# Norm squares added in pairs, pool weights folded, a late tile in halves and a new work split, in an 8-core decoder layer

## What was changed

- `norm` can work in pairs: ScalarE writes the squares as f32, VectorE adds two chunks into one bf16 tile (`sqa`), and one matmul sums the pair. The norms listed in `single`, and those of kv, q and memory, stay as they were.
- The pool group's linear map is multiplied into `W_out` once, during the weight preparation: `pool_w`, transposed on the host and scaled by `pool_scale` on VectorE (`pws`), meets the lower half of `W_out` in 8 matmuls (`wov`, k of 4 to 7). The matmuls `pw` and their copies `c_dy`, four of each per own tile, are gone.
- The last pass of the late core's last tile runs as two pieces of 256 tokens (8 and 9), each with its own final norm and output.
- At the start, the weight requests for hidden blocks 1 to 4 have other gates, tile 2 of x waits for the fourth weight block, and the memory tokens wait for the fifth and for tile 2.
- 16 tokens move from the late core to the early core (2608 and 1488).
- The numbers in `ORDER` and the constants with which `Plan` models the early DMA are replaced, and `groups` says for each FFN pass how many hidden blocks one tile takes before the next tile has its turn.

```diff
-FIRST = [(0, 512, 0), (512, 512, 0), (1024, 512, 0), (1536, 512, 0), (2048, 256, 0), (2304, 288, 0)]
-LAST = [(512 * i, 512, 32 if i == 5 else 0) for i in range(8)]
+FIRST = [(0, 512, 0), (512, 512, 0), (1024, 512, 0), (1536, 512, 0), (2048, 256, 0), (2304, 304, 0)]
+LAST = [(512 * i, 512, 48 if i == 5 else 0) for i in range(8)]
 FIRST_TILES = (0, 1, 2, 3, 4, 5)
 LAST_TILES = (5, 6, 7)
+PIECES = {False: {}, True: {8: (7, 0, 256), 9: (7, 256, 512)}}
+LAST_OUT = {False: (0, 1, 2, 3, 4, 5), True: (5, 6, 8, 9)}
...
-                 (1, (5,), ALL, True), (1, (6,), (0, 1, 2), True), (1, (7,), (0, 1, 2), True), (1, (6,), (3,), True), (1, (7,), (3,), True)),
+                 (1, (5,), ALL, True), (1, (6,), (0, 1, 2), True), (1, (7,), (0, 1, 2), True), (1, (6,), (3,), True), (1, (8, 9), (3,), True)),
...
+              single=(('ffn1', 0), ('ffn1', 2), ('ffn1', 4), ('ffn2', 0), ('ffn2', 3), ('fin', 3), ('fin', 4), ('fin', 5), ('mix', 1), ('mix', 2), ('mix', 4), ('mix', 5), ('xat', 4), ('xat', 5)),
+              groups=(5, 1, 1, 2, 1, 2, 1, 1, 1, 3, 1, 2, 2, 1, 1, 2, 1, 2, 2, 3)),
...
+              single=(('ffn1', 0), ('ffn1', 2), ('ffn1', 4), ('ffn1', 6), ('ffn2', 5), ('ffn2', 6), ('fin', 6), ('fin', 8), ('fin', 9), ('mix', 7), ('xat', 6)),
+              groups=(5, 1, 1, 2, 3, 2, 2, 2, 1, 1, 1, 1, 1, 2, 2, 2, 3, 1, 1, 1, 2, 3, 1, 1)),
...
     def ws_jobs(self, t):
 
         return ([("proj", t, i) for i in range(8)] + [("qa", t, 3), ("qr", t, 1, 1), ("rq", t, 1), ("rk", t)]
-                + [("pool", t, g) for g in range(4)] + [("pw", t, g) for g in range(4)] + [("c_dy", t, g) for g in range(4)] + [("wo", t, 7)])
+                + [("pool", t, g) for g in range(4)] + [("wo", t, 7)])
...
     def s_x(self):
-        yield from self.P.until(("d_wgu", 0, 1))
+        yield from self.P.until(("d_wgu", 0, 3))
         for i in range(2):
-            yield self.x_load(2, i, [("d_wgu", 0, 0)])
+            yield self.x_load(2, i, [("d_wgu", 0, 3)])
...
+    def paired(self, n):
+
+        return n[0] not in ("kvn", "qn", "mem") and n not in self.k["single"]
+
     def norm(self, n, nc, src, dst_freed, src_banks=()):
 
         P = self.P
         w = self.norm_width(n) / 512
         yield from P.until(*src)
         b, bf = yield from self.banks.get(self.k["ntail" if src_banks else "norm"])
+        pairs = self.paired(n)
         for c in range(nc):
+            if pairs and c % 2 == 0:
+                yield from self.sq_lock.get()
             sl, sf = yield from self.sq_slots.get()
             yield Job("act", "sq", n + (c,), 0.17 + 0.46 * w, [src[c]], slot=sl, freed=sf, src=src[c])
-            yield Job("pe", "sum", n + (c,), 0.216 * w, [("sq",) + n + (c,)], bank=b, slot=sl, freed=bf if c == 0 else ())
+            if pairs and c % 2 == 0:
+                first = sl
+                continue
+            got = ("sq",) + n + (c,)
+            if pairs:
+                self.sq_lock.put(0)
+                yield Job("dve", "sqa", n + (c,), 0.15 + 0.54 * w, [("sq",) + n + (c - 1,), got], slot=(first, sl))
+                got = ("sqa",) + n + (c,)
+                self.sq_slots.put(sl, got)
+                sl = first
+            yield Job("pe", "sum", n + (c,), 0.216 * w, [got], bank=b, slot=sl, freed=bf if c <= 1 and (pairs or c == 0) else ())
             self.sq_slots.put(sl, ("sum",) + n + (c,))
...
+    def first_gate(self, f):
+
+        return ("x", 0, f) if f < 4 else ("d_wgu", 0, 0)
...
-                yield Job("pool", "d_wgu", (si, f), 0, [("x", 0, 1 + f)] if si == 0 and f < 3 else (), slot=sl, freed=freed, sem="d_wgu%d" % sl, inc=16, size=1 << 20)
+                yield Job("pool", "d_wgu", (si, f), 0, [self.first_gate(f)] if si == 0 and f < 5 else (), slot=sl, freed=freed, sem="d_wgu%d" % sl, inc=16, size=1 << 20)
...
-            group = f1 - f0 if si == 0 else self.k["grp"] if si == max(self.last_step[0, t] for t in self.own) else 1
+            group = self.k["groups"][si]
...
+        for g in range(4):
+            yield Job("dve", "pws", (g,), 0.25, [("d_pw",)])
         for k in range(8):
-            if k < 4:
-                yield Job("pool", "d_wo", (k,), 0, up0, slot=k % 2, freed=[("wov", k - 2, 1)] if k > 1 else (), sem="d_wo%d" % (k % 2),
-                          inc=16, size=524288, near=3.0)
-                for hf in range(2):
-                    yield from P.soon(("d_wo", k), ("d_wvT",))
-                    b, bf = yield from self.banks.get(self.k["prep"])
-                    yield Job("pe", "wov", (k, hf), 0.216, [("d_wo", k), ("d_wvT",)], bank=b, freed=bf)
-                    yield Job("act", "c_wov", (k, hf), 0.60, [("wov", k, hf)] + ([("s_wo", k - 2)] if k > 1 else []), bank=b)
-                    self.banks.put(b, ("c_wov", k, hf))
-                got = [("c_wov", k, 0), ("c_wov", k, 1)]
-            else:
-                yield Job("pool", "d_stg", (k,), 0, (), slot=k % 2, freed=[("s_wo", k - 2)], sem="d_stg%d" % (k % 2), inc=16, size=524288, near=3.0)
-                got = [("d_stg", k)]
-            yield Job("sp", "s_wo", (k,), 0, got, slot=k % 2, sem="s_wo%d" % (k % 2), inc=16, size=262144)
+            yield Job("pool", "d_wo", (k,), 0, up0, slot=k % 2, freed=[("wov", k - 2, 1)] if k > 1 else (), sem="d_wo%d" % (k % 2),
+                      inc=16, size=524288, near=3.0)
+            left = ("d_wvT",) if k < 4 else ("pws", k - 4)
+            for hf in range(2):
+                yield from P.soon(("d_wo", k), left)
+                b, bf = yield from self.banks.get(self.k["prep"])
+                yield Job("pe", "wov", (k, hf), 0.216, [("d_wo", k), left], bank=b, freed=bf)
+                yield Job("act", "c_wov", (k, hf), 0.60, [("wov", k, hf)] + ([("s_wo", k - 2)] if k > 1 else []), bank=b)
+                self.banks.put(b, ("c_wov", k, hf))
+            yield Job("sp", "s_wo", (k,), 0, [("c_wov", k, 0), ("c_wov", k, 1)], slot=k % 2, sem="s_wo%d" % (k % 2), inc=16, size=262144)
...
+        yield Job("sp", "d_mem", (), 0, [("d_wgu", 0, 4), ("x", 2, 1)], inc=16, size=1 << 20)
...
-        b, bf = yield from self.banks.get(self.k["small"])
-        yield Job("pe", "pw", (t, g), 0.216, [("pool", t, g)], bank=b, freed=bf)
-        yield Job("act", "c_dy", (t, g), 0.69, [("pw", t, g)], bank=b)
-        self.banks.put(b, ("c_dy", t, g))
...
-                w.wait_ge(*D[("sq",) + k])
+                pairs = self.paired(k[:-1])
+                w.wait_ge(*D[("sqa" if pairs else "sq",) + k])
                 w.wait_ge(*D["ones",])
                 N = self.norm_width(k[:-1])
                 nc = {"kvn": 1, "qn": 2}.get(k[0], 8)
-                e.matmul(ps[:, b, 0:N], lhsT=self.ONES, rhs=self.SQ[j.slot][:, 0:N], start=k[-1] == 0, stop=k[-1] == nc - 1).then_inc(S["sum"], 1)
+                e.matmul(ps[:, b, 0:N], lhsT=self.ONES, rhs=self.SQH[j.slot][:, 0:N], start=k[-1] == (1 if pairs else 0),
+                         stop=k[-1] == nc - 1).then_inc(S["sum"], 1)
...
+                sq = self.SQ if self.paired(k[:-1]) else self.SQH
+                e.activation(out=sq[j.slot][:, 0:N], in_=src, func=AF.Square).then_inc(S["sq"], 1)
...
+            elif kind == "sqa":
+                w.wait_ge(*D[("sq",) + k[:-1] + (k[-1] - 1,)])
+                w.wait_ge(*D[("sq",) + k])
+                N = self.norm_width(k[:-1])
+                one, two = j.slot
+                e.tensor_tensor(out=self.SQH[one][:, 0:N], in0=self.SQ[one][:, 0:N], in1=self.SQ[two][:, 0:N], op=ALU.add).then_inc(S["sqa"], 1)
...
+            elif kind == "pws":
+                g, = k
+                w.wait_ge(*D["d_sc",])
+                w.wait_ge(*D["d_pw",])
+                cols = slice(g * 128, (g + 1) * 128)
+                e.tensor_scalar(out=self.POOLT[:, cols], in0=self.POOLF[:, cols], scalar1=SC[:, C_PSC + g:C_PSC + g + 1], scalar2=None,
+                                op0=ALU.mult).then_inc(S["pws"], 1)
```

More of the change, by code:

```diff
@@ L55 @@
 ORDER = {
[L56 to L65, removed]
+    False: dict(norm=1, ntail=2, unit=7, down=9, prep=9, proj=3, small=0, sc=9, pv=9, tail=2, out=7, xs=9, xo=3, xsum=8,
+              p_norms=5, p_chain=7, p_attn=5, p_in=7, p_fin=7, p_down=7, p_unit=9, p_prod=5, p_dadd=5,
+              p_keys=3, p_q=5, p_pool=8, p_exp=5, p_acc=6, p_tail=1, p_radd=8, p_xexp=3, four=0, early_out=4,
+              deep=1,
+              single=(('ffn1', 0), ('ffn1', 2), ('ffn1', 4), ('ffn2', 0), ('ffn2', 3), ('fin', 3), ('fin', 4), ('fin', 5), ('mix', 1), ('mix', 2), ('mix', 4), ('mix', 5), ('xat', 4), ('xat', 5)),
+              groups=(5, 1, 1, 2, 1, 2, 1, 1, 1, 3, 1, 2, 2, 1, 1, 2, 1, 2, 2, 3)),
+    True: dict(norm=0, ntail=2, unit=5, down=7, prep=7, proj=4, small=6, sc=0, pv=4, tail=0, out=8, xs=5, xo=5, xsum=8,
+              p_norms=0, p_chain=8, p_attn=4, p_in=1, p_fin=4, p_down=8, p_unit=8, p_prod=2, p_dadd=3,
+              p_keys=1, p_q=2, p_pool=2, p_exp=4, p_acc=4, p_tail=6, p_radd=4, p_xexp=5, four=1, early_out=2,
+              deep=1,
```

(86 more changed lines are left out.)

40 lines of the change are left out of this document (15 added, 25 removed).

## The program it belongs to

```python
h = h + 0.5 * swiglu(rmsnorm(h, ffn1_norm), ...)          # d_ff 2816
z = rmsnorm(h, mix_norm) @ w_in                           # c_q 256 | c_kv 128 | k_rope 64 | z_pool 512
a = mla_group(c_q, c_kv, k_rope, positions, ...)          # 4 heads, causal over all 4096 keys
p = pool_group(z_pool, pool_w, pool_scale)                # y = einsum('bsgc,gcd->bsgd', mean - zg, pool_w) * pool_scale
h = h + concatenate([a, p]) @ w_out
h = h + memory_cross_attention(rmsnorm(h, xattn_norm), rmsnorm(mem, mem_norm), ...)   # 256 memory tokens
h = h + 0.5 * swiglu(rmsnorm(h, ffn2_norm), ...)
out = rmsnorm(h, final_norm)
# rmsnorm(x, g) = x * rsqrt(mean(x * x) + 1e-6) * g
```

## The kernel as it stood

| what | value |
| --- | --- |
| time before, median of 3 | 1798.11 us (1797.15 to 1799.3) |
| span of the profiled execution, core 3 (late) | 1794.7 us |
| spans of the late cores 1, 3, 5, 7 | 1787.8, 1794.7, 1784.3, 1785.9 us |
| spans of the early cores 0, 2, 4, 6 | 1785.0, 1780.8, 1778.9, 1784.4 us |
| PE busy, core 3 | 1737.1 us (97%) |
| VectorE, ScalarE, GpSimd busy, core 3 | 987.2, 766.4, 196.5 us |
| norm-sum matmuls (line 1022), core 3 | 222, busy 71.0 us |
| longest wait of PE: a norm sum for the squares of x, at the start | 14.1 us on core 3 |
| PE waiting for gate and up weights in the first 60 us, core 3 | 4.2 us in 3 waits |
| PE busy in the last 35 us of core 3 (1760 to 1795) | 21.93 us |

### One profiled run, no edit

One profiled execution on the slowest core, in us unless ns is written; L12 is line 12 of the kernel. 1 busy time (PEld: TensorE's weight loads), 2 busy tenths in 40 slices (PEclk: granted clock), 3 DMA queues, 4 the chain that ended last, 5 costly groups with the idle time before them and its releaser, 6 DMA issues.

```text
span 1794.7 us, 27546 instructions; the slowest of 8 cores (1778.9 to 1794.7 us)
## 1 busy us (share of the span) xinstructions
PE 1737.1 (97%) x8266; PEld 777.7 (43%) x8266; DVE 987.2 (55%) x1608; ACT 766.4 (43%) x1371; POOL 196.5 (11%) x375
## 2 busy tenths in 40 slices
PE   5999999999999999999999999999999999999997
PEld 1444544444444444444444444444443344344443
DVE  3473644245644242655677654678768875454445
ACT  4523232143452101462565533457655754433434
POOL 1021211000101010100000000110010001022220
PEclk9999999999999999999999999999999999999999
DMA  9288987634554232334422354654453327698983
GB/s 232 46 158 173 167 179 149 163 51 101 104 155 67 49 58 47 50 64 84 91 43 41 62 112 106 97 88 91 91 80 74 65 63 156 174 150 151 156 134 113
DMA packets 99526, 189.97 MB, mean 106 GB/s; under 512 B 26160, under 2 KB 52144, under 8 KB 98224
## 3 DMA queue, kind: packets, MB, share of 16 engines
q0 software_dynamic: 53424, 117.40, 41.3%
q1 hardware_dynamic: 45952, 70.72, 12.9%
HBM read 286.72 MB, written 18.74 MB: 170 GB/s over the span
## 4 chain that ended last, share of the span: by engine, by line
PE 86%; DMA 8%; DVE 2%; issue 2%; ACT 1%; POOL 0%; DVEq 0%; SPq 0%; ACTq 0%; POOLq 0%
PE ps L1031 41%; PE ps L1041 21%; PE ps L1135 6%; PE ps L1145 4%; PE ps L1090 3%; PE ps L1165 2%; PE ps L1022 2%; PE ps L1173 2%; PE ps L1187 2%; DMA arena<-wgu 2%; DMA arena<-x 1%; DMA arena<-w_mkv 1%; DMA arena<-w_in 1%; DVE arena L1369 1%; DMA wo_s<-arena 1%
## 5 line engine op out<-in xcount | busy, mean ns | idle before, releaser
L1031 PE MATMUL ps<-arena 128*128 128x512 bf16 (+1 forms) x3872 | 867.1, 379 | 6.7 <-DMA arena<-wgu 4.2
L1031 PEld LDWEIGHTS ps<-arena 128*128 128x128 bf16 x3872 | 379.1, 98 | 459.7 <-issue 16.5
L1041 PE MATMUL ps<-arena 128*128 128x512 bf16 (+1 forms) x1936 | 435.8, 378 | 3.7 <-DMA arena<-wda 2.1
L1393 DVE SCALAR_TENSOR_TENSOR arena<-ps,arena 128x512 f32<-128x512 f32 (+1 forms) x352 | 240.3, 687 | 183.8 <-PE ps L1041 182.4
L1385 DVE TENSOR_TENSOR arena<-ps,arena 128x512 bf16<-128x512 f32 (+1 forms) x242 | 166.2, 687 | 250.5 <-PE ps L1031 214.3
L1041 PEld LDWEIGHTS ps<-arena 128*128 128x128 bf16 x1936 | 189.0, 98 | 228.9 <-issue 8.9
L1318 ACT ACTIVATE arena<-ps 128x512 bf16<-128x512 f32 (+2 forms) x336 | 166.1, 572 | 106.7 <-PE ps L1135 102.7
L1374 DVE TENSOR_TENSOR arena<-ps,arena 128x512 f32<-128x512 f32 (+1 forms) x130 | 88.9, 684 | 178.8 <-ACT arena L1247 178.6
L1225 ACT ACTIVATE arena<-arena 128x512 bf16<-128x512 f32 (+2 forms) x208 | 119.6, 610 | 156.7 <-PE ps L1022 114.2
L1251 ACT ACTIVATE arena<-ps 128x512 bf16<-128x512 f32 x112 | 66.7, 596 | 276.9 <-PE ps L1031 276.8
L1525 DVE TENSOR_TENSOR arena<-arena 128x512 f32<-128x512 f32 (+4 forms) x312 | 184.7, 645 | 0.2 <-DVE arena L1525 0.2
(11 more groups left out here) (99 smaller groups left out, 873.2 us busy)
## 6 DMA issues: line engine op xcount, KB each, us to landing
arena<-wgu POOLq DMA_DIRECT2D x132, 512.0 KB, 5.6
arena<-wdb POOLq DMA_DIRECT2D x96, 192.0 KB, 4.1
arena<-wda POOLq DMA_DIRECT2D x96, 160.0 KB, 3.8
arena<-win_s SPq DMA_DIRECT2D x34, 256.0 KB, 4.4
arena<-x SPq DMA_DIRECT2D x16, 512.0 KB, 7.4
arena<-x SPq DMA_DIRECT2D x8, 1024.0 KB, 15.4
arena<-wo_s SPq DMA_DIRECT2D x24, 256.0 KB, 2.9
arena<-xk_s SPq DMA_DIRECT2D x24, 256.0 KB, 3.3
```

The costliest lines, as they stand in the source:

```text
L1031: ins = e.matmul(ps[:, b, 0:self.fw(which, t)], lhsT=wt[:, 0 if kind == "gate" else 1, kc, :], rhs=xn[:, kc, :], start=kc == 0, stop=kc == 7)
L1041: ins = e.matmul(ps[:, b, 0:N], lhsT=wt[:, (f - f0) * 128:(f - f0 + 1) * 128], rhs=self.product(si, f, t), start=f == f0, stop=f == f1 - 1)
L1393: e.scalar_tensor_tensor(out=h, in0=ps[:, b, 0:self.fw(which, t)], scalar=0.5, in1=h, op0=ALU.mult, op1=ALU.add).then_inc(S["dadd"], 1)
```

## Expected

PE was taken as the bound, with the slowest core setting the end. Early: 1785 - 13.5 - 3 + 10 - 2, about 1776.5 us; plus 3.4 us over the span and 1 us for disturbed order: 1781 us, range 1771 to 1791.

## On the chip

Faster: a run takes 1.1% less time than it did.

The changed kernel takes 1781.3 us (median of 4) against 1798.7 us for the kernel before (4 executions beside it). The ratio is 0.9889, with a 95% interval of 0.9864 to 0.9914: 1.1% faster, by 0.9 to 1.4%. The predicted time was 1781 us.

What follows compares the result with a forecast made beforehand.

Steps and rivals of the forecast that it cites:

- The early core would set the end: End of the kernel: early core forecast at about 1776.5 us, late core at about 1769 us, so the early one ends last.
- the 3.4 us: Whole kernel: what the time has over the span, added to the early core's 1776.5 us to give 1780 us.
- Norm sums in pairs: Norms: pairing removes 60 sums on the late core and 64 on the early one, about 13.5 us each.
- VectorE has room for the adds: VectorE, late core: 60 adds for pairing, some 41 us, fit into over 800 us free.
- The rival named beforehand: Some thirty norms wait about 0.8 us each for VectorE, weight requests collide; early core about 1803 us; slower overall given 0.07.
- 16 tokens: FFNs and attention: moving 16 tokens adds 10 us to the early core and takes 6.5 us off the late one.
- Halves of the last tile: Late core's end: first piece's final norm under second's matmuls saves about 5 us, dearer matmuls return 2.3; net 2.7.
- Start: Start of both kinds of core: earlier weight requests may save 2 us of 4.2 us.
- Folding the pool map into `W_out`: Pool map: 12 matmuls removed, 8 added on the late core, 1 us; 24 less 8 on the early, 3 us.
- 1 us for disturbed order: Whole kernel: allowance of 1 us for disturbed instruction order, added to 1780 us to give 1781 us.

## Review

### Why the prediction was right

**The main cause.** The kernel is 1.1% faster because both kinds of core run fewer matmul columns in an instruction order whose parameters were fitted anew to that work. Both halves are needed. Issuing the pair sums twice, with everything else in place, put 10.3 us back on the late cores and 8.0 on the early ones, and the ratio rose from 0.9889 to 0.995. Running the new, smaller work with the order parameters of the kernel before took 1799.2 us, ratio 1.0022: all of the gain was lost, on the late cores as 23 us more of PE standing idle and 10 us more of PE busy with the same matmuls at a lower granted clock (0.9905 against 0.9960). What new parameters would bring to the old work was not run.

**The early core would set the end: right.** The sum started from the longest core of each kind and forecast 1776.5 us for the early and 1769 us for the late one, 8.5 and 25.7 us less than before. The longest cores measured 1778.0 and 1767.2 us in the mean of three executions, and the means of all early and all late cores fell by 8.5 and 26.7 us. The time was forecast at 1781 us and is 1781.3. Of the 3.4 us that were added for what the time has over the longest span, 1.5 to 1.6 were there: the 3.4 had set a median against a single execution's span.

**Norm sums in pairs, 13.5 us on each kind of core: right in kind, somewhat too large.** Doubling the sums with the order held cost the late core 10.3 us for 60, 0.17 us each, and the early one 8 to 10 us for 64. The price per matmul had been 0.231 us, from a core with 79 of 2816 records missing; where all are there (core 3 before, 3520 matmuls in 789.8 us) it is 0.224. On the late cores the sums do not lie in gaps of PE: with them doubled PE's busy time rose by 11.7 us and its idle time fell by 0.6 in the profiled executions. On the early cores busy time rose by 11.2 and idle time fell by 3.3, so there gaps took up part of them. The late cores' mean granted clock over the executions compared was 0.9955 in the changed kernel and 0.9965 with the sums doubled, so by an estimate from these figures and the span the sums would have cost 1.8 us more at an equal clock.

**VectorE has room for the adds: right for this order only.** PE waited 0.2 us for them on a late core. With the order parameters of before it waited 10.8 us for the same adds. The rival named beforehand, norms that wait for VectorE, is real, and the order decides whether it comes. It had been priced at some thirty norms, which is too many: 64 adds, four in a norm, are 16 norms on the early core.

**16 tokens, 10 us more on the early core and 6.5 less on the late: right in size.** With the order held, giving them back took 11.2 us from the early cores and added 4.1 us to the late ones; PE's busy time moved by 10.4 and 5.3 us. The move went to the side that now sets the end. At the old split the two means would have been 1759.6 and 1767.0 us, nearer to each other, though the kernel's time did not show a difference beyond its interval.

**Halves of the last tile, 2.7 us on the late core: wrong.** The step was that the final norm of the first piece runs under the second piece's matmuls. It does not: the 96 down matmuls take both pieces in turn, chunk by chunk, and the sums of both norms come behind the last of them. From the last down matmul to the end it took 15.0 us after and 13.6 us before, and with the tile whole again the late cores took 1760.4 us against 1762.9. The dearer matmuls were taken as 2.3 us; at 0.224 us for 512 columns they are 3.3, and 8 more norm sums come with two norms for one, while the busy time with the halves was 3.8 us longer. It did no harm to the time, as the late cores no longer set it.

**Start, 2 us: right in kind.** The waits for the first gate and up weights fell from 4.2 to 0.4 us on core 3, and over all eight cores PE was busy for 41.9 of the first 60 us against 39.5 before. The gates were not tried alone.

**Folding the pool map into `W_out`, 1 us late and 3 us early:** not isolated by any run. Core 3 has a new wait of 4.1 us for `W_out`, and one of 5.2 us for the memory weights fell to 1.8.

**"1 us for disturbed order": the step that failed in weight.** The new parameters of the order were taken as a small disturbance. Putting the old ones back cost 18 us of the kernel's time and 32 us on the late cores. The sum came out right because the new parameters fit. It adds up so. Early: pairs 8 to 10 us shorter, tokens 11 longer, total 8.5 to 10.6 shorter, which leaves about 12 us (10.6 - 10.1 + 11.2, by the mean of the six executions that ran the same early program) for folding, start and order, where 5 had been forecast, less 1 for the disturbance. Late: pairs 10.3, tokens 4.1, total 26.7, which leaves about 12 where 5.7 had been forecast, halves included. Too much on the sums was made good by too little on the rest; that the two met is luck. On the late cores most of these 12 us are less waiting: PE's idle time fell from 52.8 to 44.3 us in the profiled executions. On the early cores it fell only from 55.8 to 54.9. How the 12 us divide between folding, start and order stays open.

### What to carry to other kernels

Where the instruction order is computed from the work, an edit of the work is two edits. To price one part, hold the order: double an operation in place, or plan with one size and emit with another. Here that turned 30 us for 60 norm-sum matmuls into 10. And giving 16 tokens back made the early cores 1.5 us longer when the order was computed anew, but 11 us shorter with the order held. When a kernel ends with its slowest core, ask after each saving which core that is now, before work is moved onto it. And splitting the last tile did not shorten the end here, where the matmuls of both pieces alternate and the norm sums stand behind them all; look in the chain for the first piece's norm between the matmuls.

### What the runs showed of the hardware

- Waits of PE cost more than their length here, because the granted clock falls with them. With the order parameters of before, core 3 had 19.3 us of PE waits from 1300 to 1600 us against 4.0 in the changed kernel, and its granted clock was 0.92 from 1450 to 1500 us, with 187 matmuls in that stretch against 239 at a clock of 1.00 (the two are not at exactly the same work there). After waits of 0.42, 1.20, 0.41 and 2.15 us close together the granted clock of the next 10 us (1450 to 1460) was 0.75, and eight matmuls of 512 columns took 3.06 us there; a little later sixteen took 3.62. Over the four late cores the old parameters cost 23.3 us of idle time and 9.8 us of busy time for the same matmuls, at a mean granted clock of 0.9905 against 0.9960; by an estimate the clock accounts for that busy time (0.0055 of 1761 us are 9.7 us).
- Four cores with the same program and equally large inputs don't take the same time: 1766.1 to 1780.6 us over the early cores of one execution, at granted clocks of 0.992 to 0.996, and the two lowest clocks belong to the two longest spans (core 2: 1780.6 us at 0.993; core 4: 1776.7 at 0.992; cores 0 and 6: 1766.7 and 1766.1 at 0.996 and 0.995). As the slowest of eight counts, the kernel's time lies some 7 us above the early mean.
